# Four of the six modulation parts: from TensorE products in latent attention to VectorE products in the first merge

**Profiler page.** The page is one execution under the profiler, slowest core; times in us unless marked ns, Lnnn a source line. Parts: engine busy times, 40 slices in busy tenths (PEclk is TensorE's granted clock), DMA queues, the critical chain, the costliest instruction groups (busy, mean ns, idle before and its releaser), DMA issues. The chain is left out here.

```text
span 2275.3 us, 23563 instructions
## 1 busy us (share of the span) xinstructions
PE 2100.4 (92%) x9502; PEld 1595.2 (70%) x9502; DVE 1109.5 (49%) x1334; ACT 858.0 (38%) x1067; POOL 572.8 (25%) x191
## 2 busy tenths in 40 slices
PE   6999999999879999789999979999799997999997
PEld 3767755474358888577777756787688875878886
DVE  3345546545780224568888567305703246223223
ACT  4441223334222223458777448514422323212221
POOL 0412300130014445110000123440144444443441
PEclk9999999999989999899999989999999999999999
DMA  7224224231014233299999832231022332322310
GB/s 245 93 74 163 93 93 136 92 105 33 0 39 153 86 93 111 75 324 386 370 383 384 312 130 92 79 107 33 21 92 88 101 116 93 111 93 74 96 52 37
DMA packets 174670, 299.16 MB, mean 131 GB/s; under 512 B 8899, under 2 KB 66442, under 8 KB 174568
## 3 DMA queue, kind: packets, MB, share of 16 engines
q1 hardware_dynamic: 169256, 279.40, 35.9%
q0 software_dynamic: 3008, 9.93, 1.2%
q10 hardware_dynamic: 2304, 8.39, 0.9%
HBM read 274.57 MB, written 23.13 MB: 131 GB/s over the span
## 5 line engine op out<-in xcount | busy, mean ns | idle before, releaser
L130 POOL TENSOR_TENSOR region<-weights,region 128x2048 fp32r<-128x2048 f32 (+2 forms) x94 | 365.9, 3894 | 990.5 <-ACT region L124 742.6
L240 PE MATMUL ps<-region 128*128 128x512 f32 (+1 forms) x1336 | 530.7, 397 | 40.9 <-DVE region L570 12.8
L244 PE MATMUL ps<-region 128*128 128x512 f32 (+1 forms) x1336 | 519.5, 389 | 0.0
L243 PE MATMUL ps<-region 128*128 128x512 f32 (+1 forms) x1336 | 519.5, 389 | 0.0
L240 PEld LDWEIGHTS ps<-region 128*128 128x128 f32 x1336 | 259.0, 194 | 103.9 <-DVE region L130 25.6
L243 PEld LDWEIGHTS ps<-region 128*128 128x128 f32 x1336 | 259.4, 194 | 52.0 <-issue 3.9
L244 PEld LDWEIGHTS ps<-region 128*128 128x128 f32 x1336 | 258.6, 194 | 50.5
L124 ACT ACTIVATE region<-weights 128x2048 fp32r<-128x2048 f32 (+2 forms) x98 | 158.5, 1621 | 289.4 <-PE ps L244 235.7
L2973 DVE TENSOR_TENSOR region<-weights,region 128x2048 fp32r<-128x2048 f32 x92 | 209.4, 2288 | 48.2 <-ACT region L2882 47.9
L2882 ACT ACTIVATE region<-weights 128x2048 fp32r<-128x2048 f32 x92 | 176.2, 1917 | 69.2 <-DMA weights<-moe_w_up 28.6
L281 PE MATMUL ps<-region 128*128 128x512 f32 x480 | 190.8, 398 | 7.3 <-DVE region L4076 4.7
(11 more groups left out here) (441 smaller groups left out, 2707.3 us busy)
## 6 DMA issues: line engine op xcount, KB each, us to landing
weights<-w_in SPq DMA_DIRECT2D x54, 1024.0 KB, 5.3
weights<-moe_w_gate SPq DMA_DIRECT2D x32, 1024.0 KB, 7.8
weights<-moe_w_up SPq DMA_DIRECT2D x32, 1024.0 KB, 8.8
weights<-moe_w_down SPq DMA_DIRECT2D x32, 1024.0 KB, 7.6
weights<-w_mod SPq DMA_DIRECT2D x24, 1024.0 KB, 5.3
weights<-w_mlp_in SPq DMA_DIRECT2D x16, 1024.0 KB, 5.3
weights<-w_mlp_out SPq DMA_DIRECT2D x16, 1024.0 KB, 5.0
h_slots<-region SPq DMA_DIRECT2D x16, 512.0 KB
```

The source lines that it names most:

```text
L130: eng.tensor_tensor(flat(self.part(K, n, 1)), flat(self.ring.view(n)), flat(self.part(K, n, 0)).bitcast(F32), ALU.subtract).then_inc(self. ...
L240: ins = pe.matmul(out, l_hi, r_hi, start=(start and k == 0), stop=False)
L243: pe.matmul(out, l_hi, r_lo, start=False, stop=False)
L244: ins = pe.matmul(out, l_lo, r_hi, start=False, stop=(stop and k == kt - 1))
```

**Old kernel.**

- time, median of 3 runs: 2278.3 us (2266.3 to 2281.59)
- the profiled execution: its time, its span: 2277.11 us, 2275.3 us
- PE busy: 2100.4 us, 92%
- DVE busy: 1109.5 us, 49%
- ACT busy: 858.0 us, 38%
- POOL busy: 572.8 us, 25%
- DMA: 299.16 MB, mean 131 GB/s

**Task.**

```python
sc = jax.nn.silu(c)
shift1, scale1, gate1, shift2, scale2, gate2 = jnp.split(sc @ w_mod + b_mod, 6, axis=-1)
h = modulate(rms_norm(x, norm1_g), shift1, scale1)
y = token_mixer(h, hc, ...)           # attention, linear attention, hyena, merge of the three
x = x + gate1[:, None, :] * y
h = modulate(rms_norm(x, norm2_g), shift2, scale2)
x = x + gate2[:, None, :] * grouped_moe(h, ...)
```

**Change tried.** The 16 chunks of `w_mod` for the later parts leave the ring, and everything that stood beside attention goes. The first stage writes silu(c) as a row to DRAM. In the first merge the row is read back, broadcast to all 128 partitions, and `w_mod`'s later columns come in transposed form (32 tiles of 128 x 1024, 512 KB each, three slots) into the memory of x. After each of the merge's first 11 steps DVE makes three products of a tile with the row, summed along the row into one column. x is loaded again only after the last of them.

```diff
--- before.py
+++ after.py
@@ -346,10 +346,13 @@
             sp.dma_start(K.xT, T["xT"].rearrange("(t p) n -> p t n", p=P)).then_inc(x_in, 16)
             sp.dma_start(K.hcT, T["ctxT"].rearrange("(t p) n -> p t n", p=P)).then_inc(ctx_in, 16)
             r.issue_until(sp, n0 + 2 * GROUPS)
+            sp.wait_ge(act_ready, 1)
+            sp.dma_start(K.silu_row.rearrange("o (t p) -> p (o t)", p=P), sc[:, :, 0],
+                         allow_slow_non_contiguous=True).then_inc(inputs_in, 16)
             for dst, src in router_loads(K):
                 sp.dma_start(dst, src).then_inc(inputs_in, 16)
             r.issue_until(sp, n0 + 2 * GROUPS + RING)
-            sp.wait_ge(inputs_in, 64)
+            sp.wait_ge(inputs_in, 80)
 
         @block.scalar
         def _(act):
@@ -435,48 +438,49 @@
 
 
 
-    GROUPS = 8
-    BANK = 7
-
-    def __init__(self, K, signals, kb):
-        self.K, self.rows = K, K.at(kb, HALF)
-        self.rows_copied, self.turned, self.added = signals[:3]
-        self.n0 = K.ring.first("mod2")
+    TILES, SLOTS, PER = 32, 3, 3
+
+    def __init__(self, K, signals):
+        self.K = K
+        self.row_in, self.multiplied, self.added, *self.tile_in = signals[:3 + self.SLOTS]
+        self.row, self.tiles = K.at(0, D), K.at(4, self.SLOTS, D)
         self.m = K.mods[:, :].rearrange("p (j b) -> p j b", b=2)
 
-    def pe(self, pe, a):
-        K, g = self.K, a // 4
-        if a % 4 < 2 and g < self.GROUPS:
-            n = self.n0 + 2 * g + a % 4
-            arrived(K, pe, n, 1)
-            if a % 4 == 0 and g >= 1:
-                pe.wait_ge(self.added, g)
-            mod_products(K, pe, a % 4, K.ring.view(n), self.BANK).then_inc(K.ring.used, 1)
-        if a % 4 == 3 and g < self.GROUPS:
-            pe.wait_ge(self.rows_copied, g + 1)
-            mod_turn(K, pe, self.rows, self.BANK, 0).then_inc(self.turned, 1)
-
-    def act(self, act, a):
-        if a % 4 == 2 and a // 4 < self.GROUPS:
-            g = a // 4
-            act.wait_ge(self.K.ring.used, self.n0 + 2 * g + 2)
-            act.activation(self.rows, self.K.ps[:, self.BANK, :], ACT.Copy).then_inc(self.rows_copied, 1)
-
-    def dve(self, dve, a):
-        K = self.K
-        if a % 4 == 0 and 1 <= a // 4 <= self.GROUPS:
-            g = a // 4 - 1
-            j = 16 + 4 * g
-            dve.wait_ge(self.turned, g + 1)
-            bm = K.vecs[:, VEC_AT["b_mod"] + j:VEC_AT["b_mod"] + j + 4]
-            pv = K.ps[:, self.BANK, 0:8].rearrange("p (j b) -> p j b", b=2)
-            dve.tensor_tensor(self.m[:, j:j + 4, 0], pv[:, :, 0], bm, ALU.add).then_inc(self.added, 1)
-            if g == self.GROUPS - 1:
-                dve.wait_ge(self.added, self.GROUPS)
-                g2 = K.vecs[:, VEC_AT["norm2_g"]:VEC_AT["norm2_g"] + 8]
-                dve.scalar_tensor_tensor(K.gain2, self.m[:, 32:40, 0], 1.0, g2, ALU.add, ALU.mult)\
-                    .then_inc(self.added, 1)
-                dve.wait_ge(self.added, self.GROUPS + 1)
+    def step(self, i):
+
+        return range(self.PER * i, min(self.PER * (i + 1), self.TILES))
+
+    def sp(self, sp, i):
+        T = self.K.T
+        if i == 0:
+            sp.dma_start(self.row, self.K.silu_row.broadcast_to([P, D])).then_inc(self.row_in, 16)
+        for j in self.step(i):
+            if j >= self.SLOTS:
+                sp.wait_ge(self.multiplied, j - self.SLOTS + 1)
+            sp.dma_start(self.tiles[:, j % self.SLOTS, :], T["w_mod_rows"][P * j:P * (j + 1), :])\
+                .then_inc(self.tile_in[j % self.SLOTS], 16)
+
+    def sp_end(self, sp):
+        sp.wait_ge(self.multiplied, self.TILES)
+
+    def dve(self, dve, i):
+        if i == 0:
+            dve.wait_ge(self.row_in, 16)
+        for j in self.step(i):
+            w = self.tiles[:, j % self.SLOTS, :]
+            dve.wait_ge(self.tile_in[j % self.SLOTS], 16 * (j // self.SLOTS + 1))
+            dve.scalar_tensor_tensor(w, w, 1.0, self.row, ALU.mult, ALU.mult, accum_out=self.m[:, 16 + j, 0:1])\
+                .then_inc(self.multiplied, 1)
+
+    def dve_end(self, dve):
+        K, later = self.K, self.m[:, 16:16 + self.TILES, 0]
+        dve.wait_ge(self.multiplied, self.TILES)
+        bm = K.vecs[:, VEC_AT["b_mod"] + 16:VEC_AT["b_mod"] + 16 + self.TILES]
+        dve.tensor_tensor(later, later, bm, ALU.add).then_inc(self.added, 1)
+        dve.wait_ge(self.added, 1)
+        g2 = K.vecs[:, VEC_AT["norm2_g"]:VEC_AT["norm2_g"] + 8]
+        dve.scalar_tensor_tensor(K.gain2, self.m[:, 32:40, 0], 1.0, g2, ALU.add, ALU.mult).then_inc(self.added, 1)
+        dve.wait_ge(self.added, 2)
 
 
 def mod_col(K, part, t, b=0):
@@ -1477,14 +1481,13 @@
     K.load_base = K.loads(2)
 
 
-def attention_stage(K, heads, nk, scores, values, dest, scale, tmp, beside=None, issue=None, split=None,
+def attention_stage(K, heads, nk, scores, values, dest, scale, tmp, issue=None, split=None,
                     first=(), scales=None):
 
 
 
 
-    s_done, max_done, bias_done, exp_done, rec_done, normed, turned, copied, o_done, o_copied, *others = K.signals(24)
-    beside = beside(others) if beside else None
+    s_done, max_done, bias_done, exp_done, rec_done, normed, turned, copied, o_done, o_copied = K.signals(10)
     NB, NJ = heads * ST, nk // P
     Pb = K.at(tmp, 3, nk)
     PT = K.at(tmp + 3 * nk / 256, 2, NJ, S)
@@ -1516,8 +1519,6 @@
                     for cols, l, r in scores(a // ST, a % ST):
                         ins = pe.matmul(sbank(a)[:, cols], l, r, start=True, stop=True)
                     ins.then_inc(s_done, 1)
-                if beside:
-                    beside.pe(pe, a)
                 b = a - 2
                 if 0 <= b < NB:
                     pe.wait_ge(normed, b + 1)
@@ -1545,8 +1546,6 @@
                     act.activation(Pb[:, a % 3, :], sbank(a), ACT.Exp, bias=st[:, 1, a:a + 1],
                                    scale=scale if scales is None else scales[:, a:a + 1],
                                    accum_out=st[:, 2, a:a + 1]).then_inc(exp_done, 1)
-                if beside:
-                    beside.act(act, a)
                 b = a - 3
                 if b >= 0 and b % ST == ST - 1:
                     h = b // ST
@@ -1559,8 +1558,6 @@
         @block.vector
         def _(dve):
             for a in range(NB + 2):
-                if beside:
-                    beside.dve(dve, a)
                 if a < NB:
                     dve.wait_ge(s_done, a + 1)
                     dve.tensor_reduce(st[:, 0, a:a + 1], sbank(a), AX.X, ALU.max).then_inc(max_done, 1)
@@ -1595,7 +1592,7 @@
 
     attention_stage(K, 8, S + NCTX, scores, lambda h, j: K.v[:, j, (h // 4) * P:(h // 4 + 1) * P],
                     lambda h: K.yattT[:, h, :], None, 100, scales=K.at(Q_SCALE_AT, 8 * ST),
-                    beside=lambda signals: LaterMods(K, signals, 134), issue=K.ring.first("mod2") + 16,
+                    issue=K.ring.first("hy"),
                     split=K.split1, first=(K.ring.first("hy"), K.ring.first("hy") + 1))
 
 
@@ -2229,11 +2226,13 @@
         K.ring.add(name, quarter(out, q * 256))
 
 
-def merge_stage(K, name, split, branches, order, y_kb, mT, tmp, bias=None, gate=None, x_again=None):
+def merge_stage(K, name, split, branches, order, y_kb, mT, tmp, bias=None, gate=None, x_again=None,
+                later=None):
 
     r = K.ring
     (y_hi_done, y_lo_done, gate_done, y_done, sig_done, prod_done, sum_done, m_hi_done, m_lo_done, out_done,
-     x_added, x_in, *stat_signals) = K.signals(17)
+     x_added, x_in, *others) = K.signals(17 + 6)
+    stat_signals, later = others[:5], later(others[5:]) if later else None
     stats = FoldedStats(K, stat_signals, K.xT, S, K.at(tmp, 4, S), K.rstd, 0)
     n0 = r.first(name)
     NI, NO = 12, 24
@@ -2274,6 +2273,12 @@
             if x_again is not None:
                 sp.wait_ge(y_hi_done, kts[0])
                 sp.wait_ge(y_lo_done, kts[0])
+                if later:
+                    for i in range(NI - 1):
+                        r.issue_until(sp, n0 + 2 * i + 1 + RING)
+                        later.sp(sp, i)
+                    r.issue_until(sp, n0 + 2 * NI - 1 + RING)
+                    later.sp_end(sp)
                 sp.dma_start(K.xT, x_again.rearrange("(t p) n -> p t n", p=P)).then_inc(x_in, 16)
             r.issue_until(sp, n0 + 28 + RING)
 
@@ -2405,6 +2410,10 @@
                         dve.tensor_tensor(m, m, tm[:, c, :], ALU.add).then_inc(sum_done, 1)
                 if i % 4 == 3 and i < NI - 1:
                     low_branch(o + 1)
+                if later and i < NI - 1:
+                    later.dve(dve, i)
+            if later:
+                later.dve_end(dve)
             low_sum(6)
             low_sum(7)
             if x_again is not None:
@@ -4185,6 +4194,7 @@
     out["xT"] = np.ascontiguousarray(np.asarray(inputs["x"])[0].T)
     out["ctxT"] = np.ascontiguousarray(np.asarray(inputs["ctx"])[0].T)
     out["memT"] = np.ascontiguousarray(np.asarray(inputs["mem_2"])[0].T)
```

(10 more changed lines are left out.)

**Effect.** The kernel needs nearly the same time, 0.33% less.

The changed kernel takes 2267.66 us in the median of 20 runs (2262.24 to 2273.1), the kernel before 2274.87 us beside it (20 runs, 2266.3 to 2286.97). The ratio is 0.9967, with a 95% interval of 0.9954 to 0.9979: 5 to 10 us faster, 7.2 us by the medians.

What follows compares the result with a forecast made beforehand. The prediction took PE to be busy nearly all the time in latent attention, with DVE close behind. It summed 2278.3 - 7 (attention) + 1 (row store) to about 2272 us, range 2256 to 2287.

Steps and rivals of the forecast that it cites:

- a store put at 1 us: First stage: writing the row of silu(c) in small pieces may cost about 1 us.
- 24.8 us of PE work: Latent attention: PE loses modulation products, 17.1 us, and their turns, 7.7 us; eight heads give about 7 us.
- The estimate by head: Latent attention: three DVE turns, about 8.1 us, replace 9.06 us; a 16.4 us head becomes 0.7 to 1.0 us shorter.
- The merge's part: Merge: 32 DVE products of about 2.4 us, 76 us in all, and the later load of x add nothing.
- The slower path feared: Merge: DVE products hold up GpSimd's low parts, PE waits 2.4 us in 11 steps; plus 26 us, 2298 us.
- Nothing else moves: Whole kernel: the sum counted only 7 us less from attention and 1 us more from the first stage.

**Why the prediction was close in its time and wrong in two of its terms.**

The prediction said 2272 us, 2256 to 2287: about 7 us less from attention and 1 us more from the first stage, on a kernel before of 2278.3 us. Measured were 2267.66 us, 7.2 us less than the kernel before in its runs beside it (2274.87 us). So 3.4 of the 4.3 us by which 2272 is too high lie in the base, a median of three runs.

The main cause of the gain is latent attention, where PE lost its modulation products: it became 6.2 us shorter, and the prediction read that rightly. Two other terms were off by 4.5 and 4.9 us with opposite signs, and it was luck that they cancelled: a store put at 1 us started the second stage 5.5 us later, and a branch that the prediction didn't mention became 4.9 us shorter.

1. *Of the 24.8 us of PE work that leave attention, only about 7 us come off the time, since DVE stands close behind PE.* Right. From first scores to last transposes attention went from 130.9 to 124.7 us, 6.2 us. The estimate by head (three turns of DVE, each a maximum, a row scaling and a copy, instead of 9.06 us) was 0.7 to 1.0 us; the trace shows 8.19 us, so 0.87 us. PE's wait ahead of the transposes, for the PSUM tile that they share, rose from 2.6 to 17.8 us. The 24.8 us overstate what left PE, though the forecast's sum didn't rest on them: PE's busy time in the stage fell by 19.4 us, as the removed products had partly overlapped others. And one word was too loose: it isn't DVE's load alone but the chain through the single PSUM tile. With the copy out of that tile moved to a freer ScalarE, but behind its exponential, the kernel took 2271.65 us and PE waited 20.8 us; with the same copy ahead of the exponential it took 2250.48 us, the wait was 4.0 us, and attention 109.8 us. The granted clock was not what held the time: it was 0.99 in the stage before, 0.96 after and 0.97 in that last, fastest kernel. Whether an earlier copy left on DVE would do as much is open.

2. *The merge's part costs nothing.* Right. The products took 2.32 us each (2.4 estimated), 72.7 us in all, in DVE's idle time, and the merge 275.0 us instead of 274.5. With the merge's part added to the kernel before, which kept its own products, the ratio was 0.9996 (0.9979 to 1.0012). The slower path feared, 26 us by low parts of the weights held up on GpSimd, didn't come about: its operations of 128 x 2048 went from 4.71 to 4.96 us on average, and PE waited 5.5 us for a low part once, as in the kernel before.

3. *Writing the row of silu(c) in small pieces costs about 1 us.* Wrong, and the step that failed. No measurement stood behind the 1 us; I priced the store as one more item, and it holds up the small loads behind it in the queue, for which the end of the first stage waits. The store lands after 13.9 us, the last of the router's loads at 44.7 us instead of 35.9, and the second stage begins at 45.2 us instead of 39.7. With the store moved behind the weight loads and out of the stage's end, it begins at 40.1 us, and the kernel takes 2263.17 us; the time alone wouldn't show it, as the ratios of the two kernels to the kernel before (0.9961 and 0.9967) differ by less than their intervals. The Trainium skill, "DMA: Bandwidth & Descriptors", section "Specifications", states that transfers below 512 B make the DMA engine read, modify and write. The row is 1024 numbers of 4 bytes, and the trace has 10211 packets under 512 B where the kernel before has 8899; no run here shows that reading and modifying, or separates its cost from the mere number of packets.

4. *Nothing else moves.* Missing from the sum: the branch by which PE skips the stage for experts with too many tokens went from 5.29 to 0.37 us, 4.9 us on the path of all engines, nearly 900 us behind the end of attention. Given back as many instructions in attention as it had lost, small ones, PE took 5.00 us for it again. The cause shown is the number of PE instructions ahead of the branch, which took 4.68 to 5.29 us in four kernels with the old number and 0.37 to 0.46 us in four with fewer. In the long ones a 16 KB packet of the instruction queue moved within the branch and none in the 20 us before; in the short ones one moved 11 us ahead of it and none within. The Trainium skill, "Runtime: NRT & Kernel Launch", section "Instruction fetch mechanics", states that a taken branch whose target isn't among the blocks held stalls the engine until the target's block is fetched. The traces agree with that rule, by their two levels and by those packets; that the queue is PE's and the packet the target's block is inferred.

The sum of the shown terms is -6.2 + 5.5 - 4.9 = -5.6 us, within the measured 5 to 10 us. The 1.6 us left to the medians' 7.2 can't be told from the spread of single runs, which is over 10 us in either kernel and goes with the granted clock: of the changed kernel's 20 runs the fastest (2262.24 us) had 0.969 and the slowest (2273.1 us) 0.961.

**What to carry to other kernels.**

When an engine that is full loses work, look for the buffer that its next instruction will wait for, and follow how it is emptied: here only 6.2 of 24.8 us came off the time, and the order of two instructions on a third engine was worth 16 us in attention (126.2 against 109.8). A small store isn't small if loads stand behind it in the queue and a stage's end waits for them; issue it last and let its reader wait. If a change shifts the number of instructions ahead of a taken branch, compare the branch's own duration in the traces before crediting or blaming the change for some 5 us.

**What the runs showed of the hardware.**

- A taken branch on PE took either 0.37 to 0.46 us or 4.68 to 5.29 us, by the number of PE instructions ahead of it as far as eight kernels with two such numbers show; on ACT, DVE and SyncE it took 50 to 63 ns in the kernels before and after. A 16 KB packet of the instruction queue moved within each long branch, and 11 us ahead of each short one.
- One store of 1024 separate 4-byte numbers, 0.51 us to issue, took 11.3 to 14.9 us to land in six kernels. With it ahead, the issue of one small load took 4.51 us instead of 0.46, and the last of four small loads landed 8.8 us later.
- A DVE product of 128 x 1024 fp32 with a sum along the row took 2.32 us, plus 78 ns to read the sum. GpSimd's operations of 128 x 2048 in the same stage went from 4.71 to 4.96 us on average.
- ACT copies 128 x 768 fp32 from PSUM in 0.80 us, DVE in 0.95 us.
